# Buffers rotated in a two-layer decoder trunk, with the second layer's mixer weights loaded inside the first layer's last down projection

### What is the reference?

```python
def _layer(x, mem_k, mem_v, conv_buf, C0, n0, m0, lw):
    h = _rmsnorm(x, g_mix)
    proj = h @ w_in                                  # 1024 -> 2056
    z_gm, xm, o_pre, ig_pre, fg_pre = jnp.split(proj, [c0, c1, c2, c3], axis=-1)
    y_gm, v_gm = _chunk_gmlp(z_gm, gm_v_g, gm_ws, gm_bs)
...
    x = x + jnp.concatenate([y_gm, y_ml], axis=-1) @ w_out
...
    x = x + att @ w_co
    hf = _rmsnorm(x, g_ffn)
    x = x + jnp.square(jax.nn.relu(hf @ w_up)) @ w_down     # 1024 -> 4096 -> 1024
    return x, v_gm, new_buf, C, n, m

def reference(...):
    for l in range(DEPTH):                           # DEPTH = 2
        mk, mv = _mem_kv(mem_prompt, norm_mem_g[l], w_ck[l], w_cv[l])
        xp, _, bp, Cp, np_, mp = _layer(xp, mk, mv, ...)
        xs, vs, bsm, Cs, ns, ms = _layer(xs, cache_mem_k[l], cache_mem_v[l], ...)
```

### What was edited?

The small mixer weights with Wout move to the end of the arena (blk), Win to its start, and the third buffer of Wdn with rl and yo to the end. The loads of the second layer's mixer, the small weights and the first norms are issued in the last quarter of the first layer's feed-forward, when the last up projection has been read and squared; ScalarE squares tiles 0 and 1, GpSimd takes their roots, VectorE scales them behind its additions of tiles 6 and 8, and TensorE transposes the first half of tile 0 ahead of the barrier.

```diff
-        pl = [arena]
+        blk = end - 23712
+        pl = [blk]
         Wout = sb("Wout", [128, 8, D], BF16, pl)
         wq = sb("wq", [128, 4, 128], BF16, pl)
...
-        keep = pl[0]
+        assert pl[0] == end
+        keep = arena
 
         pl = [keep]
         Win = sb("Win", [128, 8, NIN], BF16, pl)
...
-        pa = [cacc_at]
+        assert pl[0] <= blk
+        pa = [cask_at]
         wsm = sb("wsm", [128, 4, 128], F32, pa)
         pstage = sb("pstage", [28, 128], F32, pa)
...
-        early_at = end - 16384 - 2 * 4096
+        early_at = blk - 16384 - 2 * 4096
...
-        pl = [arena]
+        pl = [blk]
         Bw = sb("Bw", [128, 8, D], BF16, pl)
...
         hfT = sb("hfT", [128, 8, NP + R], BF16, pl)
         aT = sb("aT", [128, 8, NP + R], BF16, pl)
         Wup = sb("Wup", [128, 3, 8, 512], BF16, [early_at])
-        Wdn = sb("Wdn", [128, 3, 4, 1024], BF16, pl)
+        Wdn = [sb("Wdn%d" % i, [128, 4, 1024], BF16, pl) for i in range(2)]
+        assert pl[0] <= nsta_at
+        pl = [blk]
+        Wdn.append(sb("Wdn2", [128, 4, 1024], BF16, pl))
         rl = sb("rl", [128, 2, 512], F32, pl)
-
         yo = sb("yo", [128, 2, D], F32, pl)
...
-        def pool_prep(e, l):
+        def pool_mix_loads(e, l):
             def win(c, c0, c1):
...
+
+        def pool_prep(e, l):
+            if l == 0:
+                pool_mix_loads(e, l)
             e.memset(Cst[:], 0.0).then_inc(s_cset, 1)
             e.memset(Cbf[:], 0.0).then_inc(s_cset, 1)
...
+                    if l + 1 < DEPTH and fq == 3 and j in (6, 8):
+                        e.wait_ge(s_gbc, 16 * (4 * (l + 1) + 1))
+                        dve_mixN(e, l + 1, 0, (j - 6) // 2)
...
+            if l + 1 < DEPTH:
+                e.wait_ge(s_ffull, up_index(l, 7) + FUP)
+                e.wait_ge(s_aT, 160 * (l + 1))
+                pool_mix_loads(e, l + 1)
+                for j in range(GT):
+                    pool_rstd(e, (l + 1) * N_PER + N_MIX + j, 128)
...
                 for j in range(GT):
-                    pe_mixN(e, l, 0, j)
+                    pe_mixN(e, l, 0, j, (0, 1) if l == 0 or j > 0 else (1,))
...
                 pe_ffn(e, l)
                 if l + 1 < DEPTH:
+                    pe_mixN(e, l + 1, 0, 0, (0,))
                     nb += 1
                     barrier(e, nb)
...
             for l in range(DEPTH):
-                for j in range(GT):
+                for j in range(GT if l == 0 else 0):
                     act_mixsq(e, l, 0, j)
...
                 act_ffn(e, l)
                 if l + 1 < DEPTH:
+                    for j in range(GT):
+                        i = add_index(l, 3, j)
+                        e.wait_ge(s_ff[i % 6], i // 6 + 1)
+                        act_mixsq(e, l + 1, 0, j)
                     nb += 1
                     barrier(e, nb)
...
                 dve_prep(e, l)
-                for j in range(GT):
+                for j in range(GT if l == 0 else 0):
                     dve_mixN(e, l, 0, j)
...
                     e.dma_start(out=xS[:], in_=I["xs"]).then_inc(s_xs, 16)
-                else:
-                    sp_rows(e, l)
                 sp_smp_rows(e, l)
...
                 e.dma_start(out=gbc[:], in_=gain.partition_broadcast(128)).then_inc(s_gbc, 16)
                 if l + 1 < DEPTH:
+                    e.wait_ge(s_ffull, up_index(l, 7) + FUP)
+                    e.wait_ge(s_aT, 160 * (l + 1))
+                    sp_rows(e, l + 1)
                     nb += 1
                     barrier(e, nb)
```

More of the change, by code:

```diff
@@ L192, in build_nc @@
         xmT = sb("xmT", [128, 4, GW + 3], F32, pl)
+        cask_at = pl[0]
         caskip = sb("caskip", [128, 4, GW], F32, pl)
@@ L210, in build_nc @@
         Ctmp = sb("Ctmp", [128, 2, 2, 129], F32, pl)
-        mixer_end = pl[0]
-        pa = [cacc_at]
+        assert pl[0] <= blk
+        pa = [cask_at]
         wsm = sb("wsm", [128, 4, 128], F32, pa)
@@ L267, in build_nc @@
         sample_end = pl[0]
-        early_at = end - 16384 - 2 * 4096
+        early_at = blk - 16384 - 2 * 4096
+        assert early_at <= cask_at
         pl = [early_at]
@@ L274, in build_nc @@
         mvb = sb("mvb", [128, 2, D], BF16, pl)
+        assert pl[0] == blk
         assert sample_end <= early_at
@@ L292, in build_nc @@
         sms = sb("sms", [128, 4, 3, 2], F32, pl)
-        assert pl[0] <= keep
         pl = [hT_at]
@@ L312, in build_nc @@
         Wup = sb("Wup", [128, 3, 8, 512], BF16, [early_at])
-        Wdn = sb("Wdn", [128, 3, 4, 1024], BF16, pl)
+        Wdn = [sb("Wdn%d" % i, [128, 4, 1024], BF16, pl) for i in range(2)]
+        assert pl[0] <= nsta_at
+        pl = [blk]
+        Wdn.append(sb("Wdn2", [128, 4, 1024], BF16, pl))
         rl = sb("rl", [128, 2, 512], F32, pl)
         yo = sb("yo", [128, 2, D], F32, pl)
-        assert pl[0] <= nsta_at
         PS = top.enter_context(nc.psum_tensor("PS", [128, 8, 512], F32))
@@ L2099, in pe_ffn @@
                             ins = e.matmul(ps[0:rows, :], lhsT=aT[:, fc, j * 128:j * 128 + rows],
-                                           rhs=Wdn[:, (2 * fq + fc // 4) % 3, fc % 4, hf * 512:(hf + 1) * 512],
+                                           rhs=Wdn[(2 * fq + fc // 4) % 3][:, fc % 4, hf * 512:(hf + 1) * 512],
                                            start=fc == 0, stop=fc == 7)
@@ L2180, in load_dn @@
             def load_dn(c):
-                e.dma_start(out=Wdn[:, c % 3], in_=I["w_down"][l][c * 512:(c + 1) * 512, :].rearrange(
+                e.dma_start(out=Wdn[c % 3][:], in_=I["w_down"][l][c * 512:(c + 1) * 512, :].rearrange(
                     "(k p) n -> p k n", p=128)).then_inc(s_wdn[c % 3], 16)
```

### What did one profiled run look like?

How to read it: one execution, slowest core, us unless ns; L and a number is a source line. 1 busy time by engine, 2 the same in 40 slices (tenths; PEclk the granted TensorE clock), 3 DMA queues, 4 the chain that set the end, 5 groups by cost and what they waited for, 6 DMA issues and landing times.

```text
span 2316.7 us, 38011 instructions; the slowest of 8 cores (2294.8 to 2316.7 us)
## 1 busy us (share of the span) xinstructions
PE 1950.2 (84%) x12578; PEld 1047.6 (45%) x12578; DVE 1069.4 (46%) x2500; ACT 911.0 (39%) x2030; POOL 644.9 (28%) x918
## 2 busy tenths in 40 slices
PE   3698984658889999999958898765689999999998
PEld 2465652323435454545435565422244454545453
DVE  2478774439643303030236878643595513030306
ACT  2566652336545020202026766524465530203033
POOL 3234331001116151514123334210011351515052
PEclk9799986779999999999978999877799999999999
DMA  9300027848566040401071000576777611212103
GB/s 214 67 2 1 2 49 136 194 143 282 188 168 100 1 73 1 73 1 19 1 105 22 1 2 1 110 129 145 237 244 207 154 35 27 47 23 51 19 1 147
DMA packets 120777, 198.15 MB, mean 86 GB/s; under 512 B 11110, under 2 KB 73510, under 8 KB 120588
## 3 DMA queue, kind: packets, MB, share of 16 engines
q0 software_dynamic: 49120, 63.74, 18.2%
q1 hardware_dynamic: 69164, 127.79, 17.6%
q10 hardware_dynamic: 2304, 4.20, 0.6%
HBM read 237.54 MB, written 22.04 MB: 112 GB/s over the span
## 4 chain that ended last, share of the span: by engine, by line
PE 61%; DVE 14%; DMA 10%; issue 7%; ACT 4%; POOL 2%; another core or an unknown queue 1%; ACTq 0%; DVEq 0%; SPq 0%; POOLq 0%
PE PS L2099 20%; PE PS L2084 19%; PE PS L721 5%; DVE KV L1955 3%; DMA Win<-w_in 3%; PE PS L1697 2%; DVE hn L499 2%; PE PS L1671 2%; DMA qb<-hqd 2%; DMA C_s<-C0b 2%; DMA C_s<-C0a 1%; PE PS L574 1%; ACT hct L846 1%; PE PS L1773 1%; DMA KV<-cv 1%
## 5 line engine op out<-in xcount | busy, mean ns | idle before, releaser
L2155 DVE TENSOR_TENSOR xP<-PS,xP 128x512 f32<-128x512 f32 x256 | 176.9, 691 | 682.8 <-PE PS L2099 682.8
L2099 PE MATMUL PS<-Wdn,aT 128*128 128x512 bf16 (+1 forms) x2176 | 471.7, 379 | 15.1 <-POOL aT L2204 15.1
L2084 PE MATMUL PS<-hfT,Wup 128*128 128x416 bf16 (+1 forms) x2560 | 456.1, 340 | 1.9 <-ACT hfT L2060 1.9
L2119 ACT ACTIVATE rl<-PS 128x416 f32<-128x416 f32 (+1 forms) x320 | 164.8, 515 | 639.6 <-PE PS L2084 637.2
L2084 PEld LDWEIGHTS PS<-hfT,Wup 128*128 128x128 bf16 x2560 | 249.8, 98 | 198.1 <-issue 8.3
L2204 POOL TENSOR_TENSOR aT<-rl 128x416 bf16<-128x416 f32 (+1 forms) x320 | 296.6, 930 | 151.8 <-ACT rl L2119 151.7
L2099 PEld LDWEIGHTS PS<-Wdn,aT 128*128 128x128 bf16 (+1 forms) x2176 | 210.7, 97 | 275.3 <-issue 21.4
L721 PE MATMUL PS<-Wout,hT 128*128 128x512 bf16 x512 | 144.2, 434 | 0.0
L491 POOL TENSOR_SCALAR nsta<-nsta 128x1 f32<-128x1 f32 (+1 forms) x66 | 16.9, 256 | 414.5 <-ACT sqj L486 252.6
L574 PE MATMUL PS<-hT,Win 128*128 128x256 bf16 x1024 | 122.9, 277 | 8.4 <-ACT cacc L771 5.9
L509 PE MATMUL PS<-identb,hn 128*128 128x128 bf16 (+1 forms) x576 | 59.3, 229 | 83.1 <-DVE hn L499 43.4
(11 more groups left out here) (326 smaller groups left out, 2752.7 us busy)
## 6 DMA issues: line engine op xcount, KB each, us to landing
KV<-ck SPq DMA_DIRECT2D x32, 1024.0 KB, 8.4
KV<-cv SPq DMA_DIRECT2D x32, 1024.0 KB, 6.7
qb<-hqd SPq DMA_DIRECT2D x32, 512.0 KB, 6.0
Wup<-w_up POOLq DMA_DIRECT2D x16, 1024.0 KB, 10.7
Wdn<-w_down POOLq DMA_DIRECT2D x16, 1024.0 KB, 15.9
xP<-xp SPq DMA_DIRECT2D x8, 1024.0 KB, 18.8
Win<-w_in POOLq DMA_DIRECT2D x8, 1024.0 KB, 30.1
y_p<-yo SPq DMA_DIRECT2D x16, 512.0 KB, 2.6
```

Source lines behind the costliest of these rows:

```text
L2084: ins = e.matmul(ps[:, 0:t1 - t0], lhsT=Wup[:, c % 3, kk, fc * 128:(fc + 1) * 128], rhs=hfT[:, kk, t0:t1], start=kk == 0, stop=kk == 7)
L2099: ins = e.matmul(ps[0:rows, :], lhsT=aT[:, fc, j * 128:j * 128 + rows], rhs=Wdn[:, (2 * fq + fc // 4) % 3, fc % 4, hf * 512:(hf + 1) * 512 ...
L2119: e.activation(out=rl[:, q % 2, 0:t1 - t0], in_=PS[:, i % 6, 0:t1 - t0], func=AF.Relu).then_inc(s_ff[i % 6], 1)
L2155: e.tensor_tensor(out=xv, in0=PS[0:ffn_rows(j), i % 6, :], in1=xv, op=ALU.add).then_inc(s_ff[i % 6], 1)
```

### What were the times without the change?

| | |
|---|---|
| time, median of 3 runs | 2330.46 us (2330.13 to 2462.74) |
| the profiled execution: its own time, its span | 2318.28 us, 2316.7 us |
| TensorE matmul busy, of the span | 84% |
| VectorE, ScalarE, GpSimd busy | 46%, 39%, 28% |
| chain that ended last, shares | PE 61%, DVE 14%, DMA 10%, issue 7% |
| of it, DMA of Win from w_in | 3% |
| stretch 1100 to 1172.5 us: TensorE busy, DMA share | 70.55 us, 0.00 |
| stretch 1172.5 to 1190 us: TensorE busy, DMA share | 1.36 us, 0.83 |

### Faster or slower?

The kernel now needs 0.8% less time.

The changed kernel takes 2315.01 us (median of 4 runs, 2313.54 to 2316.70) against 2331.78 us of the kernel before (median of 4 runs): ratio 0.992, 95% interval [0.9899, 0.9941], so it is faster by 0.8%, about 19 us by the ratio (14 to 24 by its interval; the two medians are 16.8 us apart). Measured again later it took 2315.53 us against 2336.52 us, ratio 0.9914 [0.9893, 0.9935], about 20 us. In some executions a part of the chip ran at a lowered clock, and the ratios leave these out: of the kernel before it was the run of 2462.74 us, with the norms alone late only two runs, 2318.23 and 2320.55 us, were free of it, too few for a ratio, and in the profile of the rotated buffers alone nothing is read behind the boundary of the layers.

The account below looks back on a forecast made before the run. Bound by TensorE to the end of the first layer's last down projection, then by weights still to come; 17.4 us plus 3.4 us, 20.8 us, off 2330.46 gave 2309.5 us, range 2304 to 2318 us.

Parts of the forecast that it names:

- The time, 2309.5 us, and the sum, 20.8 us: Whole kernel: 2309.5 us against 2330.46, 0.9% less; at the layer boundary 17.4 us and 3.4 us saved, together 20.8 us.
- Bound by w_in behind the barrier, nothing but small work until the value columns: After the first layer's last down matmul: 34 us of w_in loads, only small work running until the value columns arrive.
- All loads land inside the down projection: First layer's last down projection, about 59 us: loads land 29 and 47 us after issue, all there when down matmuls end.
- First projection matmul 17.4 us earlier: Second layer's mixer start: first projection matmul at about 1180 us in place of 1197.4, saving 17.4 us.
- The 3.4 us wait for the value columns goes: Second layer's mixer: TensorE's 3.4 us wait in front of the value columns at 1210.6 us disappears.
- Perhaps one more microsecond from the clock: Layer boundary: perhaps one more us saved, as TensorE was at half clock, 1.2 GHz, in the stretch that goes.
- Nothing is lost under the down projection: First layer's last down projection: loads beside the matmuls would not cost TensorE its clock or operands; 272 matmuls take about 59 us.
- The rival: Loads under the down projection halve the rate of 47 us of matmuls, costing 23 us, for 2333 us; no separate chance given.
- No cost from the new places of the buffers: Outside the boundary: no load, matmul or copy is added elsewhere, and the order of buffers inside the mixer stays.
- one term before the first matmul and one behind it: Layer boundary: 17.4 us saved up to the first projection matmul, then the 3.4 us wait before the value columns.

### Why was the prediction right, and where a step was off?

Main cause. The second layer's mixer could not start at the end of the first layer, because its weights were only requested there and its first rows only normalised there. With both in the last down projection, TensorE goes from the last down matmul to the first projection matmul of the second layer's second token group in 37.0 us in place of 57.6 (means over the 8 cores, profiled side by side), 20.6 us, and the time fell by 0.8 to 0.9% (ratios 0.992 and 0.9914, measured twice, 19 and 20 us). In the first pair of profiles the same stretch went from 55.0 to 36.9 us, 18.1 us.

- *The time, 2309.5 us, and the sum, 20.8 us.* The time was 2315.0 us, inside the range of 2304 to 2318 us; by the ratios about 19 us were saved in the first measurement and 20 in the second, with intervals of 14 to 24 and 15 to 25 us, and 18.1 and 20.6 us in the traces. The sum was sized right as far as this resolves it; inside it sizes were off and in part cancelled, as the later points show, and that part is luck.
- *Bound by w_in behind the barrier, nothing but small work until the value columns.* This reading of the kernel before was off. It came from the slowest core's chain of waits, which has 34 us of the w_in load; but on that core TensorE stood 14.8 us for the small loads and 3.4 us for w_in, and between the two it did 9.7 us of projection matmuls. In the same profile the chain through the boundary is the w_in load on 2 of the 8 cores only; on the other 6 it is the last of the small loads (6.5 to 11.4 us). Profiled again, it is w_in on 5 cores, a bias load of GpSimd on one and the small loads on 2. The two were close to a tie, and the change had to move both.
- *All loads land inside the down projection.* So it was: on the slowest core GpSimd begins to issue at 1124.9 us, the last large load takes 46.3 us from its issue at 1132.1, and the down matmuls end at 1183.6 us, 5 us behind its landing.
- *First projection matmul 17.4 us earlier.* On the core that this was read from, it went from 25.0 to 5.7 us behind the last down matmul, 19.3 us; over the 8 cores from 23.3 to 5.7 in the first two profiles, 17.6 us. What stands between the last down matmul and it was estimated at 7.6 us and took 5.7: the last addition and the barrier 1.1 us in place of 1.5, the transposes of the small weights 0.6 us in place of 2, and two of the three rounds of transpose and copy 1.2 us in place of 1.4, as the clock was still full there. For the mean of the cores this shorter rest made up for a start at 23.3 us, where the slowest core's 25.0 had been taken.
- *The 3.4 us wait for the value columns goes.* It went, to 0.5 us for ScalarE's copy. As a term for the chip it was too uniform: the first profile of the kernel before has a wait for w_in on 3 of the 8 cores (3.4, 1.4 and 0.25 us), the second on 6 of them (1.3 to 5.8 us). The stretch from the first projection matmul of group 0 to that of group 1 shrank by 0.5 us on average in the first pair of profiles and by 2.8 us in the second (34.1 to 31.3). With the weights early the cores are within 0.4 us of one another at group 1; before they were 8 us apart in the first profile and 11 us in the second.
- *Perhaps one more microsecond from the clock.* The stretch at half clock that goes did not take all of the half clock with it. In the changed kernel TensorE is granted 2.4 GHz up to the end of the down projection, then has only short pieces to do for some 6 us; from 1187.8 us four transposes take 0.59 us in place of 0.38, at a granted clock of 0.50, which is 1.2 GHz, and the first 32 matmuls of the conv columns take 5.14 us against 4.18 before on the slowest core, a loss of 1 us. But the 16 matmuls of the value columns, which in the kernel before came behind the wait for w_in at a granted clock of 0.68, took 5.23 us and take 3.61 us now, so 1.6 us come back there. On the mean of the 8 cores of the first profiles the 32 conv matmuls take about 4.9 us in both kernels, and only the slowest core had slow value columns. No run isolates this term; over the chip no gain of one microsecond is seen. The Trainium skill, "TensorE: Matmul & The Clock Gate", section "The HAM clock gate", has the rate drop when the engine falls idle and come back only with activity; the granted clock of this case agrees, 1.00 in the down projection and 0.79 in the 6.4 us behind it.
- *Nothing is lost under the down projection.* The rival had the loads slow the matmuls beside them to half rate, for 2333 us. The 272 matmuls took 58.98 us without any load beside them and 58.98 us with 122 GB/s, 216.8 ns each, at a granted clock of 1.00 in both. The same page of the Trainium skill gives 215.7 ns from start to start for 512 columns at the full clock, in "Wait — 56ns, not 53.3ns?"; the trace agrees within 1.1 ns.
- *No cost from the new places of the buffers.* With the rotated buffers alone, every load behind the barrier, the ratio to the kernel before was 1.0003 [0.9983, 1.0023], so a cost above 0.23%, 5 us, lies outside the interval.

What the prediction left out is how the gain is made up. It added one term before the first matmul and one behind it, as if each load had its own share. The parts do not add: with the GpSimd loads (w_in, w_out and the small matrices) and the mask behind them alone put back behind the barrier the stretch to group 1 was 53.7 us, 3.9 us less than in the kernel before (57.6 us); with the small loads, the mask and the norms put back instead, it was 48.8 us, 8.8 us less; both early give 20.6 us. Against the first profile of the kernel before, with 55.0 us, the three are 1.3, 6.2 and 18.1 us: the single gains are known to some 3 us only, but by either profile they fall short of the whole. Two chains ran side by side from the barrier, the large loads that end at the value columns, and the small loads, the mask, the norms and the transposes that end at the first matmul, and shortening one leaves the other standing. They also act on each other: beside the large loads the last small load landed 13.9 us behind the first issue, without them 7.0 us, and with GpSimd's loads put back the mask had to wait until GpSimd had issued them, 8.1 us. Of the second, the norms and the half transpose alone are 4.2 us (41.2 us against 37.0 us with them put back).

The comparison of the two first profiled spans would have given 2.9 us. The kernel before, profiled again, had 110.4 and 109.2 us between mixer and attention in place of 107.0 and 103.8, as the changed kernel has (110.8 and 106.6): the first profile was of a quick execution, by 12 us against the timed runs (2318.28 against 2330.46 us), and no loss there is seen.

### What carries over to other kernels?

At a barrier between two stages, list every chain that starts there (large loads, small loads, constants made from them, norms) with the time at which each ends; where two end close together, moving one forward buys little more than the distance to the next, and moving all can buy more than the sum of the single gains (20.6 us against 3.9 + 8.8 us here). Read them on all cores: the chain of the slowest core was not that of most others. A stage bound by TensorE with idle queues can carry the next stage's weights, here at no cost that the trace shows (58.98 us with them and without), if the buffers are laid so that what is still read and what is loaded do not overlap. To compare two profiles of a kernel with stages bound by memory, compare them stage by stage on all cores and profile the kernel before again beside the changed one: two profiled executions of the kernel before differed here by 16 us (2318.28 and 2334.73 us), 9 us of it between mixer and attention.

### What did the runs show of the hardware?

- Issuing is serial and not small beside a barrier: ten DMA issues of GpSimd take 8.1 us, ten of SyncE 3.9 us, and whatever stands behind them on the engine waits. The Trainium skill, "DMA: Bandwidth & Descriptors", section "Issuing engines are not separate DMA queues", calls the time to start a DMA usually small relative to the DMA itself. DMA by DMA the trace agrees, 1.0 us against 46.3 for the 2 MB load and 0.35 us against 3.2 for the last of the small ones; but ten small ones in a row add up to 3.9 us of issue, more than the 3.2 us from the last issue's end to its landing.
- Some 7.2 MB of loads (6.7 MB of them GpSimd's), at a DMA share of 0.82, did not change the time of 272 back-to-back matmuls in the second decimal (58.98 us both, on the slowest core).
- In the kernel before, where every core waits for its loads at the boundary, the cores came to group 1 after 51.5 to 62.5 us, 11 us apart; with the loads covered, 0.4 us apart.
